# A decoder block's merged mixers: forget gates on token partitions, and a timetable with its own tick and rank for each step

## The chip, the cores and the metric

One Trainium2 chip with two dies of four cores. The kernel runs on all eight cores at once. The metric is the device time of the slowest core in microseconds.

## What is computed

A decoder block over x of 4 x 4096 x 1024. In the mixer, half of the channels go through attention of 8 heads whose logits carry a forgetting term, the other half through a gated linear recurrence (HGRN2) of 4 heads in chunks of 64 tokens. Then come cross-attention over 256 memory tokens and a gated feed-forward part with a convolution of width 3, each with a residual and a layer norm.

```python
fox_logf = log_sigmoid(ff + b_fox_f)              # ff: 8 columns of x @ w_in, one a head
c = cumsum(log_f, axis=-1)                        # attention, per head
logits = q k^T / sqrt(64) + c[query] - c[key]
out = softmax(where(key <= query, logits, -inf)) @ v

f = lb + (1 - lb) * sigmoid(z); log_f = log(f)    # recurrence, per head
k_in = (1 - lb) * sigmoid(-z)
cum = cumsum(log_f within a chunk)
o = intra-chunk scores @ v + (q * exp(cum)) @ state
state = exp(last) * state + (k * exp(last - cum))^T @ v
o = o * rsqrt(mean(o^2) + eps) * norm_g * silu(g)
x = layer_norm(ALPHA * x + concat(attention, o) @ w_out)
```

Matmul operands are bf16; sums, decays and states are f32.

## The kernel before

**Stages.** A core takes one sequence's 4,096 tokens as context and owns half of it as queries, in four blocks of 512, each owned block paired with the block ahead of it (2,048 queries and 8 more for the convolution's edge). The program has two stages: `mix` (both mixers) and `post` (the rest). The change is in `mix` alone.

**Groups, steps, pairs.** `mix` has 16 groups n = 4p + j: pair p of the attention heads with head p of the recurrence, and query block j. A group has 8j + 8 attention steps (`STEPS`), one for each tile of 128 keys, so a pair p has 80 steps, and all four 320. In a step TensorE makes two score matmuls (`pe_scores`, one a head) and eight value matmuls (`pe_values`), and ScalarE two exponentials (`act_exps`). Scores go through four PSUM banks, exponentials through eight tiles.

**Phases.** What else a group needs is cut into phases: projections of x (`k`, `vi` four times, `f` twice, `q`, `qr`, `g`), each eight matmuls of 512 columns or sixteen of 256 into PSUM bank 6 or 7 and an eviction by VectorE (phase name with `_d`); the recurrence's gates (`s1` to `s4` on ScalarE; `kf`, `kd` on POOL; the scan `sum`, `tails`, `mids`, `ktl`, `qt`, `qe` on VectorE; `ends`, `tail_e`, `e_neg`, `e_pos` on ScalarE), its turned keys (`T`), chunk scores (`sc`), states (`st`, `st_o`, `st_d`, `sb`), outputs (`ho`, `o`) and norm (`square`, `ss`, `ss_d`, `comb`, `eu`, `gain`, `mixed`); the turned attention output (`ot`); and the edge queries (`hp`, `hs`, `hx`, `hv`, `ht`). Blocks of x come by DMA from POOL's queue (`load`, two buffers `xb`).

**What sets the order.** There is no scheduler at run time. `plan` gives each phase a tick, a step's number; ticks below 0 lie ahead of the first step. Each engine's program is written by walking the ticks: on TensorE at tick t the scores of step t + 1, the phases of t, the values of t; on ScalarE the exponentials of t, then its phases; on VectorE the norm of a group that has just ended, then its phases. Queues are in order, and semaphores make one engine wait for another. `fill` puts a TensorE phase on the first tick from a wanted one at which bank 6 or else bank 7 is free. Before, a group's projections are spread evenly over 16 to 24 ticks in a fixed order, all later phases follow at fixed distances that are the same for each j, and within a tick the phases stand in the order in which they were planned, those of TensorE last.

**Forget gates.** In pair 0, `gate(b)` for each of eight blocks of 512 tokens multiplies x by the gate's 8 columns, put in three places among 96, so that heads lie on partitions (L552). ScalarE takes the logarithm (L782, L785), VectorE scans over the tokens (L912), splits the sum into three bf16 parts (`dve_split`, L892 to L899), `own` does the same for the queries' part, `turn` brings it back to tokens on partitions (L562), and VectorE adds the parts (L939 to L960). `Bk[j]`, the exponentials' bias, and `F2[j]`, the diagonal tiles' query term, come out.

## Time and profile before

| | us |
|---|---|
| three runs | 1708.16, 1710.55, 1793.67 |
| median | 1710.55 |
| profiled execution, span of the slowest core (7) | 1706.2 |
| spans of all cores | 1696.1 to 1706.2 |
| TensorE / VectorE / ScalarE / POOL busy | 1435.2 / 938.9 / 944.3 / 319.9 |

The page's times are of one profiled execution and count from its first instruction; the runs' times are of other executions. A row of a timeline gives start, length, engine, line, and in brackets how long the engine sat idle before it and what ended that.

### The profile page before, as it was taken

What the parts mean: (1) busy time and instruction counts of PE and PEld (TensorE: products, weight loads), DVE (VectorE), ACT (ScalarE), POOL (GpSimd) and SP (SyncE); (2) the same over time, 40 slices, a digit from 0 to 9 for tenths busy, and PEclk for the clock granted to TensorE, in tenths of its full rate; (3) what the DMA queues carried; (4) which work ended last, traced back from release to release, by engine and by line L of the source; (5) the groups of instructions that cost most, each with busy time, mean ns of one, the idle gap of its engine ahead of it and who ended that gap; (6) DMA issues with size and microseconds to landing.
All of it is one profiled execution on the core that took longest, in us unless ns stands there. A gap on an engine that the chain in (4) does not pass through costs nothing. (4 is left out here: it accounts for less than half of the span.)

```text
span 1706.2 us, 33471 instructions; the slowest of 8 cores (1696.1 to 1706.2 us)
## 1 busy us (share of the span) xinstructions
PE 1435.2 (84%) x10549; PEld 794.7 (47%) x10549; DVE 938.9 (55%) x1821; ACT 944.3 (55%) x1609; POOL 319.9 (19%) x365
## 2 busy tenths in 40 slices
PE   4458677887878888788778696999999999998998
PEld 1234344554545445454445353544455555553443
DVE  2555654444344444444442474348888888883344
ACT  0216556765667657666668374346876666662111
POOL 1111102111121111211211110000044444440000
PEclk8789889999889989999896798999999999999999
DMA  8142112142122321222120666111333333322323
GB/s 133 26 69 50 26 26 51 29 91 50 26 51 50 70 51 32 45 51 51 26 38 15 142 156 136 26 26 75 149 47 59 59 60 59 57 44 70 122 99 111
DMA packets 29814, 108.79 MB, mean 64 GB/s; under 512 B 3432, under 2 KB 3944, under 8 KB 24400
## 3 DMA queue, kind: packets, MB, share of 16 engines
q0 software_dynamic: 19696, 69.72, 24.6%
q1 hardware_dynamic: 9952, 36.95, 6.3%
q8 instruction: 93, 1.52, 0.4%
q14 instruction: 73, 0.60, 0.1%
HBM read 159.60 MB, written 16.78 MB: 103 GB/s over the span
## 5 line engine op out<-in xcount | busy, mean ns | idle before, releaser
L773 ACT ACTIVATE sb_PT<-ps,sb_Bk 128x512 bf16<-128x512 f32 (+3 forms) x640 | 380.9, 660 | 260.8 <-PE ps L514 201.8
L1486 PE MATMUL ps<-at_XT,at_WU 128*128 128x413 bf16 (+1 forms) x1760 | 309.1, 338 | 0.9 <-DVE at_TA L1740 0.9
L1486 PEld LDWEIGHTS ps<-at_XT,at_WU 128*128 128x128 bf16 x1760 | 171.5, 98 | 137.4 <-issue 1.3
L585 PE MATMUL ps<-sb_WA,at_xb 128*128 128x256 bf16 x1024 | 141.2, 298 | 35.9 <-DVE sb_KT L971 13.7
L1740 DVE SCALAR_TENSOR_TENSOR at_TG<-ps,sb_pp,at_TG 128x411 f32<-128x411 f32 (+1 forms) x220 | 140.9, 641 | 51.4 <-ACT at_TG L1624 51.4
L1387 POOL TENSOR_TENSOR at_H<-at_TG,at_TA 128x411 bf16<-128x411 f32 (+1 forms) x110 | 116.5, 1059 | 252.7 <-ACT at_TG L1632 252.6
L541 PE MATMUL ps<-sb_V,sb_PT 128*128 128x65 bf16 x2368 | 139.7, 201 | 26.2 <-DVE sb_On L1155 20.0
L1418 PE MATMUL ps<-at_WD,at_H 128*128 128x512 bf16 x704 | 154.9, 384 | 4.7 <-POOL at_H L1387 4.7
L541 PEld LDWEIGHTS ps<-sb_V,sb_PT 128*128 128x128 bf16 x2368 | 111.4, 102 | 75.1 <-issue 54.9
L1740 DVE SCALAR_TENSOR_TENSOR at_TA<-ps,sb_pp,at_TA 128x411 f32<-128x411 f32 (+1 forms) x220 | 139.9, 636 | 5.4 <-ACT at_TA L1624 5.4
L585 PEld LDWEIGHTS ps<-sb_WA,at_xb 128*128 128x128 bf16 x1024 | 103.9, 106 | 72.4 <-issue 52.3
L514 PE MATMUL ps<-sb_QT,sb_KT 64*128 64x512 bf16 (+3 forms) x640 | 127.0, 393 | 0.7 <-issue 0.2
L1418 PE MATMUL ps<-W,sb_A 128*128 128x512 bf16 x512 | 117.1, 383 | 0.1
L1624 ACT ACTIVATE at_TG<-ps,sb_pp 128x411 f32<-128x411 f32 (+1 forms) x110 | 76.5, 695 | 73.2 <-PE ps L1486 73.2
L1418 PEld LDWEIGHTS ps<-at_WD,at_H 128*128 128x128 bf16 x704 | 69.5, 99 | 90.1 <-issue 8.9
L576 PE MATMUL ps<-at_xb,sb_WA 128*128 128x512 bf16 x256 | 74.8, 445 | 26.0 <-ACT sb_lm L856 10.5
L984 DVE CAST sb_V<-ps 128x256 bf16<-128x256 f32 x64 | 27.3, 426 | 121.0 <-PE ps L585 120.6
L1624 ACT ACTIVATE at_TA<-ps,sb_pp 128x411 f32<-128x411 f32 (+1 forms) x110 | 76.5, 695 | 28.0 <-PE ps L1486 28.0
L1543 ACT ACTIVATE at_junk<-at_yo,at_st 128x1024 bf16<-128x1024 f32 x16 | 18.4, 1152 | 128.8 <-DVE at_st L1676 128.8
L419 POOL DMA_DIRECT2D at_xb<-xP x30 | 17.4, 582 | 330.1 <-PE ps L616 160.8
L467 POOL CAST sb_Sbf<-sb_Sal 128x512 bf16<-128x512 f32 (+1 forms) x48 | 24.2, 506 | 273.3 <-DVE sb_Sal L1099 273.2
L1418 PEld LDWEIGHTS ps<-W,sb_A 128*128 128x128 bf16 x512 | 49.6, 99 | 55.0 <-issue 2.4
(226 smaller groups left out, 2144.6 us busy)
## 6 DMA issues: line engine op xcount, KB each, us to landing
at_xb<-xP POOLq DMA_DIRECT2D x32, 1024.0 KB, 8.5
at_WU<-wslab POOLq DMA_DIRECT2D x68, 256.0 KB, 4.7
at_xin<-xn SPq DMA_DIRECT2D x16, 512.0 KB, 4.4
x2s<-at_X SPq DMA_DIRECT2D x16, 512.0 KB, 2.7
at_xo_in<-x2s SPq DMA_DIRECT2D x16, 512.0 KB, 4.3
out<-at_xo SPq DMA_DIRECT2D x16, 512.0 KB, 2.9
at_WD<-w_down POOLq DMA_DIRECT2D x22, 256.0 KB, 4.0
sb_WB<-winB POOLq DMA_DIRECT2D x4, 1024.0 KB, 12.8
```

Of the source, the lines that this page charges most:

```text
L467: e.tensor_copy(out=Sbf[:, a:b, :], in_=Sal[:, a:b, :]).then_inc(*state_b(n, k))
L514: mm = e.matmul(ps[i[x]][:, 0:512 - off], KT[p % 2][r, 128 * kt:128 * kt + 128], QT[n % 2][r, off:512], start=True, stop=not diag)
L541: mm = e.matmul(ps[4 + x][:, 65 * q:65 * q + 65], PT[(2 * t + x) % NPT][:, 128 * q - off:128 * q - off + 128], V1[p % 2][:, kt, x, :], sta ...
L576: mm = e.matmul(pt[:, :], WA[p % 2][:, c, 0:128], xb[k][:, c, :], start=(c == 0), stop=(c == NCH - 1))
L585: mm = e.matmul(pt[:, 256 * t:256 * t + 256], xb[k][:, c, 256 * half + 128 * t:256 * half + 128 * t + 128], WA[p % 2][:, c, 128:384], star ...
L773: e.activation(out=PT[no % NPT][:, 0:512 - off], in_=ps[sring.of.get((t, x), 0)][:, 0:512 - off], func=AF.Exp, scale=0.125, bias=Bk[j][:, ...
L984: e.tensor_copy(out=V1[p % 2][:, t:t + 2, :, 0:64], in_=src[:, :, 0, :].rearrange("p t (x d) -> p t x d", x=2))
L1387: e.tensor_tensor(out=H[:, i, 411 * j:411 * j + m], in0=TG[k][:, 0:m], in1=TA[k][:, 0:m], op=ALU.mult).then_inc(*gated(i, j))
L1418: mm = e.matmul(ps[i][0:n, :], lhsT, wgt[:, c, half * 512:(half + 1) * 512], start=(c == 0), stop=(c == nk - 1))
L1486: mm = e.matmul(ps[k][:, 0:w], WU[n % 4][:, c, :], XT[:, c, 411 * j:411 * j + w], start=(c == 0), stop=(c == NCH - 1))
L1624: e.activation(out=(TG if br else TA)[k][:, 0:m], in_=ps[ring.of.get(("u", i, j, br), 0)][:, 2:m + 2], func=AF.Identity, bias=pp[:, PP_CB ...
L1740: e.scalar_tensor_tensor(out=buf[:, 0:m], in0=ps[ring.of.get(("u", i, j, br), 0)][:, c0:c0 + m], scalar=pp[:, cw:cw + 1], in1=buf[:, 0:m], ...
```

## The change

The gate now multiplies with tokens on partitions: 64 matmuls of 8 columns for a pair of blocks, the x tile as weights, 4 gates instead of 8. The logarithm works on 64 columns; it is split into three bf16 parts, and the running sum over tokens is made by matmuls with triangular and all-ones matrices (`pe_gate_sums`, phase `cum`, 30 matmuls) and a carry between gates. `Bk` and the edge queries' sums come straight from it; only the diagonal term is split and turned once a gate (`turn`). The scan, the wide splits, `own` and the eight turns go.

The plan is made by `timetable()` from tables: `FILLS_AT` gives each projection and gate its tick (one set for pair 0, one for the others, four entries each), `OFF` the distance of each later phase from what it follows, for each j, and `RANK` the order within a tick on all engines. Two projections may stand in one tick, in banks 6 and 7. Since the order of users is no longer fixed, waits are written for each (`x_used` for a block's load, `once` for inputs).

```diff
+RANK = {'turn': -1, 'k': -5.25, 'vi': -3.25, 'q': 0.25, 'f': -5.5, 'hp': -5, 'qr': -0.5, 'g': -1.25, 'T': -5, 'sc': 8,
...
+    {('vi', 0, 1): -32, ('vi', 0, 0): -31.9, ('vi', 1, 1): -28, ('f', 0): -26, ('k', 0): -25, ('f', 1): -23,
...
-                        t = max(t, begin + i * length // len(todo))
...
+            t = at[key] = fill(t, HOLD.get(key[0], 1), *ph)
+            do(t + 1, ph[0] + "_d", *ph[1:])
...
+        for ph, of in CHAIN:
+            at[ph,] = at[of,] + off[ph]
+            do(at[ph,], ph, n)
...
-                for t in plan:
-                    plan[t] = sorted(plan[t], key=lambda ph: ph[0] in FILLS)
+    for t in plan:
+        plan[t] = sorted(plan[t], key=lambda ph: RANK.get(ph[0], 0))
...
+                def x_used(e, n, k):
+                    e.wait_ge(*proj_ps.past("k", n, k))
+                    e.wait_ge(*proj_ps.past("vi", n, k, 0))
+                    e.wait_ge(*proj_ps.past("vi", n, k, 1))
+                    e.wait_ge(*f_ps.past(n, k))
...
-                    e.wait_ge(*(g_ps.past(n - 1) if k else f_ps.past(n - 1, 0)))
+                    x_used(e, n - 1, k)
...
-                    for c in range(NCH):
-                        mm = e.matmul(pt[0:96, :], wff[:, c, :], xb[b % 2][:, c, :], start=(c == 0), stop=(c == NCH - 1))
-                    mm.then_inc(*gate_ps(b))
...
+                    for k in range(2):
+                        once(e, x_in[k], j)
+                        for t in range(4):
+                            i = 32 * k + 8 * t
+                            for c in range(NCH):
+                                mm = e.matmul(pt[:, i:i + 8], xb[k][:, c, 128 * t:128 * t + 128], wff[:, c, :], start=(c == 0),
+                                              stop=(c == NCH - 1))
+                    mm.then_inc(*gate_ps(j))
...
+                def pe_gate_sums(e, j):
...
+                    for g in range(3):
+                        for i in range(8):
+                            last = 11 if i < 3 else 10 if i == 3 else 9
+                            e.matmul(pt[:, 8 + 8 * i:8 * last], ones_1[:],
...
+                def dve_split(e, done, j, src, hi, mid, lo, r):
+
+                    e.tensor_copy(out=hi, in_=src).then_inc(*done("hi", j))
...
+                    e.tensor_tensor(out=carry[:], in0=pt[:, 8, :], in1=carry[:], op=ALU.add).then_inc(*carried(j))
```

TensorE at the start, group 0, before: L552 is the gate, L576 `k`, L585 `vi`, L595 `f`, L562 and L565 the turned gate sums, L602 `q`, L625 `hp`, L609 `qr`, L616 `g`, L673 the turned decayed keys (`T`).

```order
L552 MATMUL ps6<-at9_xb0_44,sb31_wff 96x512 x8
L576 MATMUL ps6<-at9_xb0_44,sb19_WA0 128x512 x8
L585 MATMUL ps6<-sb19_WA0,at9_xb0_44 128x256 x32
L595 MATMUL ps6<-at9_xb0_44,sb21_WB0 128x512 x8
...
L552 MATMUL ps6<-at10_xb1_45,sb31_wff 96x512 x8
L576 MATMUL ps6<-at10_xb1_45,sb19_WA0 128x512 x8
L585 MATMUL ps6<-sb19_WA0,at10_xb1_45 128x256 x32
L602 MATMUL ps6<-at10_xb1_45,sb21_WB0 128x512 x8
L595 MATMUL ps6<-at10_xb1_45,sb21_WB0 128x512 x8
...
L616 MATMUL ps6<-at10_xb1_45,sb21_WB0 128x512 x8
L673 MATMUL ps6<-sb2_cst,sb74_kd 128x128 x8
```

The same place in the changed kernel: L636 is the gate, L692 `f`, L682 `vi`, L645 the first of the sums, L671 `k`, L710 `qr`, L701 `q`, L779 the turned decayed keys.

```order
L636 MATMUL ps6<-sb23_wff,at8_xb0_44 128x8 x32
L636 MATMUL ps6<-sb23_wff,at9_xb1_45 128x8 x32
L692 MATMUL ps6<-at8_xb0_44,sb13_WB0 128x512 x8
L682 MATMUL ps7<-sb11_WA0,at9_xb1_45 128x256 x16
L645 MATMUL ps6<-sb26_Lg,sb2_cst 128x88 x3
...
L671 MATMUL ps7<-at8_xb0_44,sb11_WA0 128x512 x8
L692 MATMUL ps7<-at9_xb1_45,sb13_WB0 128x512 x8
L710 MATMUL ps6<-at9_xb1_45,sb13_WB0 128x512 x8
...
L728 MATMUL ps6<-sb10_xh,sb13_WB0 128x8 x24
L701 MATMUL ps7<-at9_xb1_45,sb13_WB0 128x512 x8
L779 MATMUL ps6<-sb2_cst,sb71_kd 128x128 x8
```

The second forget projection has moved from the ninth projection to the fourth, the gate reads both blocks at once, and banks 6 and 7 take turns.

VectorE in pair 2 at the first step of group 10, before: after the norm of group 9 (`On1`) come the scan of group 10 (`R3`), the key eviction of group 11 from bank 6, the copy of group 9's edge output, and group 9's output copy (`osb`).

```order
L1155 TENSOR_TENSOR sb43_On1<-ps5,sb45_rc1 128x4x64
L1029 SCALAR_TENSOR_TENSOR sb69_R3<-sb66_rmask,sb68_R2 128x1024
L971 CAST sb23_KT0<-ps6 128x512
L1110 COPY sb96_oh<-ps7 128x2
L1033 TENSOR_TENSOR sb68_R2<-sb69_R3 128x448
L1036 TENSOR_TENSOR sb68_R2<-sb69_R3 128x576
L1116 COPY sb91_osb<-ps6 128x512
```

The same place in the changed kernel.

```order
L1247 TENSOR_TENSOR sb40_On1<-ps5,sb42_rc1 128x4x64
L1202 COPY sb93_oh<-ps7 128x2
L1070 CAST sb17_V1_0<-ps6 128x4x64
L1072 CAST sb61_vt0<-ps6 128x256
L1208 COPY sb88_osb<-ps7 128x512
L1057 CAST sb15_KT0<-ps6 128x512
L1117 SCALAR_TENSOR_TENSOR sb66_R3<-sb63_rmask,sb65_R2 128x1024
```

The scan has moved behind the edge copy, the evictions and the output copy, and group 9's output comes out of bank 7.

ScalarE in pair 2, in group 11's steps, before: the chunk-end exponentials of group 12 (`el0`, which read the scan), the logarithm for group 11's norm out of bank 6 (`lm`), and the edge queries' exponential (`Ph`).

```order
L838 ACTIVATE sb81_lg0<-sb81_lg0 128x512
L814 ACTIVATE sb83_el0<-sb69_R3 128x10
L856 ACTIVATE sb93_lm<-ps6 128x512
L866 ACTIVATE sb62_Ph<-sb61_Mh 128x448
L773 ACTIVATE sb36_PT2<-ps2,sb56_Bk3 128x512
```

The same place in the changed kernel.

```order
L973 ACTIVATE sb59_Ph<-sb58_Mh 128x448
...
L963 ACTIVATE sb90_lm<-ps6 128x512
L924 ACTIVATE sb65_R2<-sb65_R2 128x1024
...
L937 ACTIVATE sb70_Ec<-sb66_R3 128x514
...
L920 ACTIVATE sb80_el0<-sb66_R3 128x10
L883 ACTIVATE sb31_PT0<-ps0,sb53_Bk3 128x512
```

The chunk-end exponentials now come two steps behind the logarithm and behind all other exponentials of their group.

## Rows read from the trace of the kernel before

**Rows 1.** Stretches of the span: start:end, length, then each engine's busy time (instructions).
```profile
core 7: us, PE busy (x) PEld busy (x) DVE busy (x) ACT busy (x) POOL busy (x), PEclk, DMA share, GB/s
0.00:120.80 120.80, 59.12 (x305) 29.22 (x305) 50.33 (x107) 18.33 (x26) 15.95 (x25) 0.83 0.49 80
120.80:351.00 230.20, 178.58 (x1664) 107.48 (x1663) 124.48 (x259) 139.05 (x229) 35.85 (x35) 0.91 0.21 38
351.00:559.30 208.30, 170.31 (x1614) 101.64 (x1613) 94.39 (x204) 134.61 (x221) 36.70 (x38) 0.91 0.28 51
559.30:764.10 204.80, 166.81 (x1617) 100.35 (x1613) 94.17 (x204) 134.74 (x221) 35.67 (x36) 0.93 0.28 50
764.10:942.40 178.30, 142.94 (x1365) 83.61 (x1362) 76.36 (x169) 125.21 (x211) 30.15 (x29) 0.84 0.18 31
942.40:1706.20 763.80, 717.43 (x3997) 372.42 (x3997) 499.13 (x879) 392.34 (x701) 165.62 (x202) 0.97 0.37 83
```
**Rows 2.** Timeline of TensorE ahead of the first score matmul (L514).
```profile
32.54 2.67 PE L595 MATMUL ps<-at_xb,sb_WB 128*128 128x512 bf16 x8 [3.52 <-DMA sb_WB<-winB]
...
59.71 1.03 PE L595 MATMUL ps<-at_xb,sb_WB 128*128 128x512 bf16 x4
...
63.27 0.74 PE L625 MATMUL ps<-sb_xh,sb_WB 128*128 128x8 bf16 x24 [1.14 <-DVE sb_ck L943]
...
68.89 1.89 PE L616 MATMUL ps<-at_xb,sb_WB 128*128 128x512 bf16 x8 [0.94 <-DVE sb_qr L1006]
79.78 1.01 PE L673 MATMUL ps<-sb_cst,sb_kd 128*128 128x128 bf16 x8 [8.99 <-POOL sb_kd L459]
...
91.02 3.62 PE L552 MATMUL ps<-at_xb,sb_wff 128*96 128x512 bf16 x8 [0.52 <-DVE sb_oh L1110]
...
120.82 0.61 PE L514 MATMUL ps<-sb_QT,sb_KT 64*128 64x512 bf16 x4
```
**Rows 3.** Groups by line, 0 to 351 us: count, busy us, mean ns, idle before.
```profile
L552 PE MATMUL ps<-at_xb,sb_wff 128*96 128x512 bf16 x64 | 23.0, 524 | 20.3 <-DMA at_xb<-xP 14.0 <-DVE sb_cqh L951 5.6 <-DVE sb_oh L1110 0.5
...
L897 DVE CAST at_G<-at_rest 32x512 bf16<-32x512 f32 x12 | 7.1, 589 | 0.2
...
L562 PEld LDWEIGHTS ps<-sb_cst,at_F 96*128 96x128 bf16 x32 | 1.8, 100 | 8.2 <-issue 8.0
```
**Rows 4.** Whom TensorE waited for in pair 0 (120.8 to 351): us, times, longest.
```profile
PE ps L585 <- DVE sb_A L1161: 5.6, 1, 5.6
...
PE ps L576 <- ACT at_spt L782: 4.5, 2, 2.4
...
PE ps L552 <- DVE sb_cqh L951: 2.1, 2, 1.2
```
**Rows 5.** Whom TensorE waited for in pair 2 (559.3 to 764.1).
```profile
PE ps L697 <- DVE sb_Sal L1099: 4.9, 3, 2.3
PE ps L541 <- DVE sb_On L1155: 4.8, 2, 2.9
PE ps L732 <- DVE sb_KT L971: 3.7, 1, 3.7
PE ps L576 <- ACT sb_lm L856: 3.5, 1, 3.5
...
PE ps L732 <- DVE sb_oh L1110: 2.4, 1, 2.4
```
**Rows 6.** Timeline of VectorE around the first of these waits.
```profile
630.71 2.29 DVE L1029 TENSOR_TENSOR_SCAN sb_R<-sb_rmask,sb_R 128x1024 f32<-128x1024 bf16 x1 [1.59 <-ACT sb_R L808]
632.92 0.67 DVE L971 CAST sb_KT<-ps 128x512 bf16<-128x512 f32 x1
```
**Rows 7.** Timeline of ScalarE around the wait on the logarithm (L856).
```profile
734.27 0.22 ACT L814 ACTIVATE sb_el<-sb_R 128x10 f32<-128x10 f32 x1 [1.40 <-DVE sb_R L1029]
734.41 0.60 ACT L856 ACTIVATE sb_lm<-ps 128x512 f32<-128x512 f32 x1
...
735.37 1.26 ACT L773 ACTIVATE sb_PT<-ps,sb_Bk 128x512 bf16<-128x512 f32 x2
```
**Rows 8.** Whom TensorE waited for from 884 to 942.4 us (group 15's own steps).
```profile
PE ps L541 <- DVE sb_On L1155: 4.7, 1, 4.7
```

More of the change, by code:

```diff
@@ L404, in take, with once @@
                     return ps[b]
+                seen = set()
+                def once(e, signal, *event):
+                    if (signal, event) not in seen:
+                        seen.add((signal, event))
+                        e.wait_ge(*signal.past(*event))
                 def go(e, phases, t):
@@ new lines, in pe_gate @@
+                def pe_gate(e, j):
+                    pt = take(e, ("gate", j), gate_z, j)
+                    once(e, wff_in)
+                    for k in range(2):
[6 more added lines that the diff above has]
+                    mm.then_inc(*gate_ps(j))
@@ new lines, in pe_gate_sums @@
+                def pe_gate_sums(e, j):
+                    pt = take(e, ("cum", j), carried, j)
+                    once(e, cst_in)
+                    e.wait_ge(*split.past(j))
+                    for g in range(3):
+                        e.matmul(pt[:, 0:88], cst[:, C_TO:C_TO + 128], Lg[:, g].rearrange("p t h -> p (t h)"), start=(g == 0), stop=False,
+                                 skip_group_check=True)
+                    for g in range(3):
+                        for i in range(8):
+                            last = 11 if i < 3 else 10 if i == 3 else 9
+                            e.matmul(pt[:, 8 + 8 * i:8 * last], ones_1[:],
+                                     Lg[:, g, i, :].unsqueeze(1).broadcast_to([128, last - i - 1, 8]), start=False, stop=False,
+                                     skip_group_check=True)
+                        mm = e.matmul(pt[:, 80:88], cst[:, C_NL:C_NL + 128], Lg[:, g, 3, :], start=False, stop=(g == 2),
+                                      skip_group_check=True)
+                    mm.then_inc(*cum_ps(j))
@@ L703, in pe_sums @@
                         e.wait_ge(*kdT_sb.past(n))
+                        for i in range(4):
+                            once(e, proj, "vi", n, i // 2, i % 2)
                     for s in ((0, 2), (4, 6), (8,))[k]:
@@ new lines, in dve_gate @@
+                def dve_gate(e, j):
+                    e.wait_ge(*gate_ps.past(j))
+                    if j:
+                        e.wait_ge(*split.past("r", j - 1))
+                    e.tensor_tensor(out=gz[:], in0=bank("gate", j)[:, 0:64].rearrange("p (t h) -> p t h", h=8),
+                                    in1=pp[:, PP_BF:PP_BF + 8].unsqueeze(1).broadcast_to([128, 8, 8]), op=ALU.add).then_inc(*gate_z(j))
+                def dve_split(e, done, j, src, hi, mid, lo, r):
+                    e.tensor_copy(out=hi, in_=src).then_inc(*done("hi", j))
+                    e.wait_ge(*done.past("hi", j))
+                    e.tensor_tensor(out=r, in0=src, in1=hi, op=ALU.subtract).then_inc(*done("r", j))
+                    e.wait_ge(*done.past("r", j))
+                    e.tensor_copy(out=mid, in_=r).then_inc(*done("mid", j))
+                    e.wait_ge(*done.past("mid", j))
+                    e.tensor_tensor(out=lo, in0=r, in1=mid, op=ALU.subtract).then_inc(*done(j))
```

511 lines of the change are left out of this document (247 added, 264 removed), and 47 rows, old and new, of tables (FILLS_AT, OFF).

## The prediction

> **What bounds the kernel now.** I read the stages first, then who TensorE waits for in each, then the timelines around the longest waits. [rows 1] cut the execution at the first score matmul (120.8 us), at the first score of each further head pair (351.0, 559.3, 764.1), and at the end of the mixers (942.4). The rest, 763.8 us, is cross-attention and the feed-forward part, which the change doesn't touch. In pairs 1 and 2 TensorE is busy 170.3 of 208.3 and 166.8 of 204.8 us; ScalarE 134.6 and 134.7, VectorE some 94. So TensorE is the nearest bound, and what lies over its work is 38 us of idle time a pair. In pair 0 the idle time is 230.2 - 178.6 = 51.6 us and VectorE has 124.5 us of work, 30 more than in pair 2: that is the forget gates' share. Ahead of the first score TensorE works only 59.1 of 120.8 us. The reader is to see three things: a start made of latencies, a first pair with an extra load on VectorE, and steady pairs with 18% idle.
>
> The waits in the steady pairs are few and long [rows 5]: single waits of 3.7, 3.5 and 2.4 us. [rows 6] show the first: VectorE reaches the scan of group 10 (630.71), waits 1.59 us for ScalarE ahead of it, scans for 2.29 us, and only then evicts the key projection from bank 6, for which TensorE's output matmuls of group 9 are waiting. [rows 7] show the second: ScalarE stands 1.40 us in front of the chunk-end exponentials, which need the scan, and behind them is the logarithm that frees bank 6 for the next key projection. Both are an in-order queue that meets one late step; they are not a shortage of any engine. The third has the scan of group 9 ahead of the copy of the halo output on VectorE.
>
> **The change part by part.** The sum is made against the span of 1706.2 us; the median of the runs is 4.4 us over it, which I add at the end.
>
> 1. *The start, to the turn of the decayed keys.* Before, the first forget projection waits until its weights land (32.54), the second one ends at 59.71 + 1.03 = 60.74, and the turn starts at 79.78 [rows 2], 19.0 us later, 9.0 of them a plain wait. In the new order the gate alone runs ahead of 32.5, so three projections that used to fill that wait come after it, which the count below contains. But the second forget projection is now the fourth projection where it was the ninth. Three projections at the half rate that 91.02 shows (3.62 us for eight matmuls of 512), the sums, one eviction wait of 0.94 and one projection at 1.89 [rows 2] end it at 32.5 + 10.9 + 1.5 + 0.9 + 1.9 = 47.7; plus the same 19.0 us is 66.7. The row of work ahead of the turn says the same: eleven projections at 1.89 (20.8), 5.2 for the three slow ones, four eviction waits (3.8; two banks alternate now where all went to bank 6), halo, turns and sums 2.9, in all 32.7, or 65.2. So the turn is some 13 us earlier.
>
> 2. *From there to the first score.* 41.0 us before, of which the recurrence of group 0 alone holds TensorE from 79.78 to 91.02 [rows 2], mostly waiting. Now nine projections of group 1 stand between its pieces: 17.0 us, plus the gate 2.0, the sums 1.5, six eviction waits 5.6, and of the 11.2 us of recurrence I leave 5, in all 31. First score at about 98: **-23 us** with part 1. Bounds: -10 if the whole recurrence stays uncovered and the half clock lasts; -33 if the banks never wait.
>
> 3. *Gates on tokens.* A gate was 8 matmuls of 512 columns for each 512 tokens (23.0 us for all eight [rows 3], the cold ones at 3.62). It becomes 64 matmuls of 8 columns for 1,024 tokens, each with its own weights. The nearest row is the halo projection: 24 matmuls of 8 columns, each with own 128x128 weights, in 0.74 us, 31 ns each [rows 2], so 2.0 us a gate; double that at half clock. The 30 sum matmuls are bounded by 31 ns and twice that: 0.9 to 1.9. So on TensorE the gate work is about even in pair 0. Three projections that stood inside the pair now run ahead of it: **-6 us** (0 to -9). Against this change speaks a rule: the Trainium skill, TensorE: Matmul & The Clock Gate, section LDWEIGHTS, has a load take its columns over 1.2 GHz, 107 ns for 128 columns. By it 64 loads are 6.8 us a gate, an estimate, if nothing hides them; the load's own duration agrees (100 ns [rows 3]).
>
> 4. *VectorE in pair 0.* Two scans, three splits over 512 columns (the casts of one step of them alone sum to 7.1 us [rows 3]) and the turned copies go; 16 instructions on 8 to 512 columns come for each 1,024 tokens. No row shows those; between nothing and the 0.67 us of an eviction [rows 6] they are 0 to 11 us, and I take 4, near the small ones. So most of the 30 us excess goes. What it delays on TensorE is named by three rows: the copy of A behind the split (5.6), ScalarE's gate (4.5), the turned columns (2.1) [rows 4]: **-12 us** (0 to -30, the whole excess).
>
> 5. *Ticks and ranks in pairs 1 and 2.* The order puts group 10's scan behind the output copy and the key eviction, gives group 9's output matmuls bank 7, moves the chunk-end exponentials behind the logarithm, and puts the halo output's copy ahead of the scan. So 3.7 + 3.5 + 2.4 = 9.6 us of a pair go [rows 5]; 4.9 us on the state recurrence and 4.8 on the normalized outputs stay, being chains of their own. What is late next is ScalarE: seven ticks a pair now hold two projections, so 43 of 80 are without one where 36 were, and such a tick is paced by its two exponentials (1.26 us [rows 7]). That is at most 9 us a pair; I cost it at nothing, since ScalarE is busy only 66% and can run ahead. **-19 us** for both pairs (+18 to -40, half the idle).
>
> 6. *Pair 3.* The same two waits without the halo one, about 6 us, and the last group's scan and exponentials leave its own 32 steps, where TensorE waits once for 4.7 us for the outputs' norm [rows 8]: **-9 us** (0 to -20).
>
> 7. *Clock.* Granted 0.91, 0.91 and 0.93 in pairs 0 to 2 [rows 1]. Two levels make that 14 to 18% of the time at 1.2 GHz, so 15 to 20 us of a pair are lost to it. It falls after waits; with about a quarter of the waits gone I take a quarter of that in each of three pairs: **-12 us** (0 to -25).
>
> DMA: a block's next load now waits for all its users instead of the last by the old order, and still has at least 5 ticks ahead of its first user. POOL's other steps queue behind it, but at those ticks its users are done. I cost it at nothing; uncovered it would be a few microseconds at the two weight loads inside the pairs.
>
> Sum: -23 - 6 - 12 - 19 - 9 - 12 = -81; 1706.2 - 81 + 4.4 = **1630 us**.
>
> **The rivals.**
> *The waits only move* (17%). Every queue stays in order, so another late step may take the place of the scan. Then parts 5 to 7 give nothing: 1670 us. For it: half of a pair's idle time is in shorter waits that no row of the list stands out with, and the double ticks bring new bank conflicts. Against: each long wait has one named blocker, and the order moves that one.
> *More comes out* (21%). The four pairs hold 163 us of idle time [rows 1]. If half of it goes instead of the 40 counted, 42 us more: 1588 us. For it: no engine is above 85% in a pair.
> *Slower* (7%). One mechanism: in the 24 ticks with two projections TensorE issues no scores for some 3.8 us, ScalarE has one step's exponentials (1.26 us) to do, and idles for 2.5 us: 61 us. With parts 5 to 7 gone too, 1630 + 61 + 40 = 1731 us. It decides if ScalarE can't make the time up in the emptier ticks, that is if it is near 90% busy; it is at 66% [rows 1], which speaks against it.
> *Uncovered weight loads* (5%). If each of the 64 loads of a gate costs the 100 ns of the row instead of 31, four gates cost 26 us instead of 8: 1648 us. The Trainium skill's rule in part 3 would have it so. The halo row, with the same loads, speaks against it.
>
> **How the numbers follow.** The forecast has 50%. The range must leave out no more than 2 in 10: it takes in the forecast with its bounds, the rival of the moved waits and most of the better one, and leaves out the slower one: 1585 to 1688. A measurement of this kernel tells 2%, 34 us, from no change: the border is 1676. All but a few in a hundred of the forecast, the better case and the weight loads lie below it, and a little over half of the moved waits: 80% faster, 13% the same, 7% slower.
>
> **What would show it.** First score near 98 us (before 120.8), the first turn of the decayed keys near 66. A gate of 64 matmuls in 2 to 4 us. VectorE in pair 0 near 100 us. In pairs 1 and 2 the waits on the key eviction and on the logarithm at most 1 us each, idle near 28 us, each pair near 195 us. The forecast is wrong if ScalarE's waits for scores appear behind the double ticks, if a load's landing ends a wait of TensorE, or if the sums of the idle stay and only their names change.

## The result and the profile after

The changed kernel takes 1530.2 us (median of four runs, 1525.87 to 1665.29) against 1709.36 for the kernel before on the same chip. The ratio is 0.8946 (95% interval 0.8928 to 0.8964), some 180 us less. The forecast was 1630 with a range of 1585 to 1688: right in the direction, outside the range, the gain less than half of what came. Ratios here and below leave out runs in which the cores of one die showed a lower granted clock, so a median over all runs can lie above what its ratio gives, and the rows of run 2, whose profiled execution was such a one, are from a core of the other die. A time in us given behind a ratio is the ratio times the median of the kernel before on the same chip.

The profiled execution has its slowest core at 1529.2 us. These are its stretches, cut at the same events as [rows 1]: length, each engine's busy time with its instructions, then the granted clock of TensorE.

```profile
core 1: us, PE busy (x) PEld busy (x) DVE busy (x) ACT busy (x) POOL busy (x), PEclk, DMA share, GB/s
0.00:96.00 96.00, 53.34 (x480) 32.65 (x481) 32.79 (x87) 16.78 (x25) 13.04 (x24) 0.93 0.62 93
96.00:286.20 190.20, 168.01 (x1770) 103.22 (x1766) 101.51 (x231) 130.21 (x223) 36.48 (x35) 0.92 0.26 45
286.20:453.30 167.10, 156.15 (x1619) 96.25 (x1615) 96.99 (x204) 132.31 (x221) 39.59 (x40) 1.00 0.35 63
453.30:621.50 168.20, 156.06 (x1616) 96.04 (x1615) 97.13 (x204) 132.52 (x221) 35.61 (x37) 1.00 0.35 63
621.50:767.40 145.90, 132.23 (x1370) 79.43 (x1368) 76.20 (x165) 123.97 (x211) 27.97 (x28) 0.93 0.22 42
767.40:1529.20 761.80, 715.92 (x3997) 372.03 (x3997) 499.79 (x881) 391.03 (x701) 165.40 (x202) 0.97 0.36 84
```

Against [rows 1], in us:

| stretch | forecast | measured | idle of TensorE | busy of TensorE |
|---|---|---|---|---|
| start | -23 | -24.8 | -19.0 | -5.8 |
| pair 0 | -22 | -40.0 | -29.4 | -10.6 |
| pair 1 | -13.5 | -41.2 | -27.0 | -14.2 |
| pair 2 | -13.5 | -36.6 | -25.9 | -10.8 |
| pair 3 | -9 | -32.4 | -21.7 | -10.7 |
| rest | 0 | -2.0 | | |

(The forecast's 12 us for the clock are spread over pairs 0 to 2.) The columns to look at are the first and the clock: pairs 1 and 2, whose work did not change, lost 71% and 68% of their idle time, and their clock is 1.00, so next to nothing of them is left at 1.2 GHz. Their TensorE is now busy 93% of the time.

The largest waits of TensorE in pair 2 answer to [rows 5]: engine, line, what it waited for, us in all, times, longest.

```profile
PE ps L719 <- issue: 1.3, 1, 1.3
PE ps L623 <- ACT sb_PT L883: 1.3, 5, 0.3
PE ps L850 <- DVE sb_vt L1072: 1.3, 1, 1.3
PE ps L850 <- ACT sb_osq L957: 1.3, 1, 1.3
```

None of the five names of [rows 5] is left, neither the three that the prediction took away (key eviction, logarithm, halo output) nor the two that it let stand (state, normed outputs).

The start, on TensorE, answers to [rows 2].

```profile
14.29 0.99 PE L636 MATMUL ps<-sb_wff,at_xb 128*128 128x8 bf16 x32 [14.29 <-DMA at_xb<-xP]
25.58 1.00 PE L636 MATMUL ps<-sb_wff,at_xb 128*128 128x8 bf16 x32 [10.30 <-DMA at_xb<-xP]
32.66 3.57 PE L692 MATMUL ps<-at_xb,sb_WB 128*128 128x512 bf16 x8 [6.08 <-DMA sb_WB<-winB]
...
42.46 1.89 PE L692 MATMUL ps<-at_xb,sb_WB 128*128 128x512 bf16 x8 [0.94 <-DVE sb_KT L1057]
...
61.03 0.61 PE L779 MATMUL ps<-sb_cst,sb_kd 128*128 128x128 bf16 x8 [0.49 <-DVE sb_gh L1108]
...
86.28 1.75 PE L636 MATMUL ps<-sb_wff,at_xb 128*128 128x8 bf16 x64
...
96.00 0.61 PE L596 MATMUL ps<-sb_QT,sb_KT 64*128 64x512 bf16 x4
```

First score at 96.0 (98 forecast), the turn of the decayed keys at 61.0 (66 to 67 forecast), its wait of 9.0 us shrunk to 0.5, a gate's 64 matmuls in 1.75 to 1.99 us (2.0).

### The profile page after: what moved, and what is told of

Same layout as the page of the kernel before. It is cut to its first block and busy times, and to the rows that moved or that the text cites. A ratio compares the mean times of both kernels' runs of the same rounds, so it can differ in the third digit from the quotient of the medians.

```text
span 1529.2 us, 34281 instructions; the slowest of 8 cores (1510.1 to 1529.2 us)
## 1 busy us (share of the span) xinstructions
PE 1381.7 (90%) x10837; PEld 779.6 (51%) x10837; DVE 904.4 (59%) x1771; ACT 926.8 (61%) x1601; POOL 318.1 (21%) x365
## 3 DMA queue, kind: packets, MB, share of 16 engines
q8 instruction: 96, 1.57, 0.4%
## 5 line engine op out<-in xcount | busy, mean ns | idle before, releaser
L883 ACT ACTIVATE sb_PT<-ps,sb_Bk 128x512 bf16<-128x512 f32 (+3 forms) x640 | 376.8, 661 | 128.9 <-PE ps L596 93.6
L623 PEld LDWEIGHTS ps<-sb_V,sb_PT 128*128 128x128 bf16 x2368 | 107.1, 99 | 60.1 <-issue 37.8
L682 PE MATMUL ps<-sb_WA,at_xb 128*128 128x256 bf16 x1024 | 127.4, 281 | 10.7 <-DMA at_xb<-xP 4.2
L682 PEld LDWEIGHTS ps<-sb_WA,at_xb 128*128 128x128 bf16 x1024 | 99.9, 101 | 37.0 <-issue 21.9
L1766 DVE SCALAR_TENSOR_TENSOR at_yo<-at_xo_in,ps 128x512 f32<-128x512 f32 x32 | 22.0, 688 | 95.0 <-PE ps L1512 95.0
L692 PE MATMUL ps<-at_xb,sb_WB 128*128 128x512 bf16 x256 | 66.0, 404 | 10.5 <-DMA sb_WB<-winB 6.1
L1535 PE MATMUL ps<-at_XT,at_WU 128*128 128x411 bf16 (+1 forms) x320 | 58.7, 344 | 11.8 <-DMA at_WU<-wslab 11.8
```

Source lines behind the costliest of these rows:

```text
L623: mm = e.matmul(ps[4 + x][:, 65 * q:65 * q + 65], PT[(2 * t + x) % NPT][:, 128 * q - off:128 * q - off + 128], V1[p % 2][:, kt, x, :], sta ...
L682: mm = e.matmul(pt[:, 256 * t:256 * t + 256], xb[k][:, c, 256 * half + 128 * t:256 * half + 128 * t + 128], WA[p % 2][:, c, 128:384], star ...
L692: mm = e.matmul(pt[:, :], WB[p % 2][:, c, 0:128], xb[k][:, c, :], start=(c == 0), stop=(c == NCH - 1))
L883: e.activation(out=PT[no % NPT][:, 0:512 - off], in_=ps[sring.of.get((t, x), 0)][:, 0:512 - off], func=AF.Exp, scale=0.125, bias=Bk[j][:, ...
L1535: mm = e.matmul(ps[i][:, 0:w], WU[n % 4][:, c, :], XT[:, c, c0:c0 + w], start=(c == 0), stop=(c == NCH - 1))
L1766: e.scalar_tensor_tensor(out=yb[0:n, cs], in0=r[0:n, cs], scalar=ALPHA, in1=ps[ring.of.get(("y", ln, t, half), 0)][0:n, :], op0=ALU.mult, ...
```

## The experiments

Unless said otherwise an experiment starts from the changed kernel and touches only pairs 1 to 3, whose instructions are the same before and after; only their order differs.

**1. The gates alone.** All tables back to the old timetable, in pair 0 too.

```diff
-FILLS_AT = [{('vi', 0, 1): -32, ('vi', 0, 0): -31.9,
+FILLS_AT = [{('k', 0): -32, ('vi', 0, 0): -31, ('vi', 0, 1): -29,
...
+OFF = 8 * [{'lg': 2, 's1': 1, 's2': 1, 's3': 1, 's4': 1, 'kf': 1, 'sum': 1,
...
-        plan[t] = sorted(plan[t], key=lambda ph: RANK.get(ph[0], 0))
+        plan[t] = sorted(plan[t], key=lambda ph: ph[0] in FILLS)
```

> The forget gates of the changed kernel (tokens on partitions, sums by a matmul), with the old timetable everywhere: the old ticks of the projections, one set of distances, projections at the back of each tick; two projections of group 3 stand two ticks later so that the order holds together. It tells how much of the 179 us the gates alone bring. The prediction's theory (its steps 1 to 4): the start, the gates' TensorE work and VectorE's 23 us of freed time in pair 0 are worth 23 + 6 + 12 = 41 us, so about 1668 us, with VectorE near 100 us in pair 0. Rival, the timetable does it: the gates only take work off VectorE, which was no bound, and the waits of the first pair stay; then at most 15 us of gain, 1695 us or more, and the waits for VectorE in pair 0 keep at least two thirds of their 51 us.

Ratio 0.9834 (0.9816 to 0.9851), 1680 us by it: 28 of the 180 us, between the 1668 of the prediction's theory and the 1695 of its rival. Start and pair 0 of its trace:

```profile
0.00:112.70 112.70, 57.46 (x421) 30.56 (x421) 34.22 (x84) 14.05 (x22) 16.03 (x25) 0.79 0.53 85
112.70:321.20 208.50, 175.47 (x1836) 107.74 (x1835) 98.83 (x231) 135.02 (x225) 35.09 (x33) 0.92 0.22 42
```

Pair 0 gains 21.7 us, with VectorE at 98.8 us, as forecast. That is close to the prediction's 6 + 12 + 4 for the gates, VectorE and that pair's share of the clock, but the parts differ: 18.6 us of it are idle time, 3.1 busy time. Of the three waits that the prediction named there (5.6, 4.5 and 2.1 us, [rows 4]) only 0.6 us is left. The start gains 8.1; the other 16.7 of its 24.8 come only with the new timetable, and so do 18 more in pair 0.

**2. Old order in pairs 1 to 3.** The base for what follows (the old ranks hold from tick 62 on, that is in the last 18 steps of pair 0 too).

```diff
+FILLS_AT = [{('k', 0): -32, ('vi', 0, 0): -31, ('vi', 0, 1): -29, ('f', 0): -27,
...
+            ] + FILLS_AT[4:]
+OFF = 4 * [{'lg': 2, 's1': 1, 's2': 1, 's3': 1, 's4': 1, 'kf': 1, 'sum': 1,
...
+            ] + OFF[4:]
-        plan[t] = sorted(plan[t], key=lambda ph: RANK.get(ph[0], 0))
+        plan[t] = sorted(plan[t], key=lambda ph: (ph[0] in FILLS) if t >= 62 else RANK.get(ph[0], 0))
```

> The changed kernel with the old ticks, distances and ranks in head pairs 1 to 3; start and pair 0 as changed. It is the base for the next runs and tells whether the gains of the stages add. Stages that add: what pairs 1 to 3 gained between the two traces, 41 + 37 + 32 = 110 us, is lost again, so about 1640 us, the first score stays at 96 us and pair 0 at 190 us, pairs 1 and 2 go back to 205 to 208 us with 20 to 35 us of half clock each. Rival, stages are coupled (pair 0's end or its clock lives on pair 1's plan): pair 0 also grows by 10 us or more, 1650 or more; or pairs 1 to 3 keep a part because the first pair leaves them ahead: 1625 or less.

Ratio 0.9603 (0.9587 to 0.9619), 1640 us. Pairs 1 and 2 on core 1:

```profile
284.00:491.50 207.50, 169.72 (x1616) 101.69 (x1613) 94.21 (x204) 134.45 (x221) 37.13 (x38) 0.91 0.30 51
491.50:699.70 208.20, 169.53 (x1617) 101.94 (x1613) 94.86 (x204) 134.40 (x221) 36.65 (x38) 0.92 0.30 51
```

They are back at 38 us of idle time each, as before the change, while the first score (95.9) and pair 0 (188.1) stay as in the changed kernel. The stages add: the order of pairs 1 to 3 alone is worth 112 us.

**3. Only the named waits taken out of that old order.**

```diff
-        plan[t] = sorted(plan[t], key=lambda ph: (ph[0] in FILLS) if t >= 62 else RANK.get(ph[0], 0))
+        plan[t] = sorted(plan[t], key=lambda ph: (1 if ph[0] in FILLS else 0.5 if ph[0] in ("sum", "ends") else 0)
+                         if t >= 62 else RANK.get(ph[0], 0))
```

> As the run with the old timetable in pairs 1 to 3, but in their ticks the scan of the decays and the chunk-end exponentials stand behind everything else that VectorE and ScalarE have in the same tick. It takes away just the waits that the prediction named (3.7, 3.5 and 2.4 us, once a group). The prediction's theory, that these few waits are what the new order is worth and the rest is fixed: 9.6 us a pair, some 25 to 30 us below the run with the old timetable, and half of that again if the clock follows. Rival, many short waits on the two banks at the latency of an in-order queue: what waited there waits at the next late step, at most 3 us a pair, so within 9 us of the run with the old timetable, and idle time in pair 2 stays above 30 us.

Ratio 0.9587 (0.9568 to 0.9607), 1638 us: 3 us in three pairs, inside the interval. Waits in pair 2 of run 2 (L853 is the output matmuls, L683 a key projection, L694 a value projection):

```profile
PE ps L853 <- DVE sb_KT L1069: 4.0, 1, 4.0
PE ps L683 <- ACT sb_lm L975: 3.5, 1, 3.5
PE ps L694 <- DVE sb_KT L1069: 2.6, 2, 2.2
PE ps L853 <- DVE sb_oh L1214: 2.6, 1, 2.6
```

The same pair of run 3 (L815 is the state, L635 the values of attention):

```profile
PE ps L694 <- DVE sb_KT L1069: 5.0, 3, 2.6
PE ps L815 <- DVE sb_Sal L1203: 4.9, 3, 2.3
PE ps L635 <- DVE sb_On L1259: 4.7, 2, 2.9
PE ps L694 <- DVE sb_osb L1220: 3.4, 1, 3.4
...
PE ps L683 <- ACT sb_lm L975: 1.8, 1, 1.8
```

The wait of the output matmuls for the halo copy is in no row, that for the key eviction is 0.5 us, and the logarithm's has halved: 7.8 us less. In their place the value projections wait for the evictions of a key projection and of the outputs, 5.8 us more. The pair's idle time is 37.3 us against 38.7 in run 2. The prediction's method, to name the longest waits and count them as won, falls here.

**4, 5, 6, 8. Projections, distances, ranks.** Four kernels with the new ranks: old distances (4), old ticks of the projections (5), the ranks alone (8), and all new but the norm's distances (6). In 5 the norm's distances and those of the chunk scores stay old, since with the new ones the steps wait in a circle; so 6 is its counterpart, up to the chunk scores.

```diff
 # 4
+OFF = 4 * [{'lg': 2, 's1': 1, 's2': 1, 's3': 1, 's4': 1, 'kf': 1, 'sum': 1,
...
 # 5
+FILLS_AT = [{('k', 0): -32, ('vi', 0, 0): -31, ('vi', 0, 1): -29, ('f', 0): -27,
...
+PART = {'o': 2, 'o_d': 1, 'square': 1, 'ss': 1, 'ss_d': 1, 'comb': 1, 'eu': 1, 'gain': 1, 'mixed': 1, 'sc_d': 1, 'sc': 0}
+OFF = [{k: PART.get(k, d[k]) for k in d} for d in OFF[:4]] + OFF[4:]
 # 6
+PART = {'o': 2, 'o_d': 1, 'square': 1, 'ss': 1, 'ss_d': 1, 'comb': 1, 'eu': 1, 'gain': 1, 'mixed': 1}
+OFF = [{k: PART.get(k, d[k]) for k in d} for d in OFF[:4]] + OFF[4:]
```

> The changed kernel with the new ticks of the projections and the new ranks, but the old distances between the steps of a recurrence, in pairs 1 to 3. Theory that the placement of the projections is nearly all (they stand two at a tick and cover the latencies of norm and recurrence): within 20 us of the changed kernel, 1530 to 1550, idle time in pair 2 under 17 us. Theory that the distances are the cure (a step is asked for only when it can be there): 1590 or more, with the waits of the recurrence back at 4 to 5 us each. Theory that only the two together do it: between, about 1570.

> New distances and ranks in pairs 1 to 3, but the projections at their old ticks, one at a tick; the distances from the output matmuls to the mixed output and around the chunk scores stay old too, since the steps wait in a circle with the new ones there. The counterpart of the run with new projections and old distances (1630 us, 10 below the run with all old). Theory that the distances are the cure by themselves: 1560 or less, idle time in pair 2 under 20 us. Theory that either half alone leaves the waits, since a step that comes later must find a free bank and the projections must fill what it leaves: 1600 to 1640, idle time in pair 2 above 28 us.

> The changed kernel with the old distances of the norm alone in pairs 1 to 3 (output matmuls, square, sums of squares, combination, gain, mixed output); all else new. It asks whether each wait has its own distance or the plan holds only as a whole. Each its own: what comes back is the waits of the outputs, at most 4 us a pair with as much again by the clock, 1528 to 1555. As a whole: bank waits of other steps come back too, 1570 or more.

> The new ranks within a tick alone in pairs 1 to 3; ticks of projections and distances old. The prediction counted on ranks for two of its three named waits. Prediction's theory: 10 us a pair less than with all old (1640), about 1612. Rival: order within a tick matters little while the steps' ticks are what makes them late: 1630 to 1648.

| new ranks, and | projections old | projections new |
|---|---|---|
| distances old | 0.9521 (8): 1627 us | 0.9542 (4): 1630 us |
| distances new but the norm's | 0.9516 (5): 1626 us | 0.9255 (6): 1581 us |
| distances new | not tried | 0.8946: 1529 us |

All intervals are within 0.0024 to both sides. The ranks give 13 us of the 112. On top of them the new projections alone give nothing more, the new distances alone nothing more; together they give 46 us, and with the norm's distances 98. So 4 came out as the theory of the distances had it, 5 refuted that they do it by themselves, 6 is what was expected if the plan holds only as a whole (1570 or more), and 8 fell between its two theories. Whether projections and distances need the new ranks too was not tried. What each half leaves can be read from pair 2. With old distances and new projections (4) the state (L806) and the chunk scores (L790) wait most:

```profile
PE ps L806 <- DVE sb_Sal L1194: 6.0, 4, 1.9
PE ps L790 <- ACT sb_kdT L954: 5.0, 4, 2.2
```

With new distances and old projections (5) the state (L813) waits less, and the key and value projections (L681, L692) wait for evictions:

```profile
PE ps L681 <- DVE sb_R L1095: 4.3, 1, 4.3
PE ps L813 <- DVE sb_Sal L1201: 3.1, 2, 1.7
...
PE ps L692 <- DVE sb_osb L1218: 2.8, 1, 2.8
```

The wait for the normed outputs, 4.7 in runs 2 and 3, is in no row of run 4 and is 0.7 in run 5: either half takes it. The state's is 6.0 in 4, 3.1 in 5 and in no row of the changed kernel: for the state it takes both.

**7, 12. One distance back.** The turn of attention's outputs (7), the state (12).

```diff
 # 7
+PART = {'ot': 2, 'ot_d': 1, 'hs': 6, 'hv': 5}
+OFF = [{k: PART.get(k, d[k]) for k in d} for d in OFF[:4]] + OFF[4:]
 # 12
+PART = {'st': 2, 'st_o': 1, 'st_d': 1, 'sb': 1, 'st2': 1, 'ho': 1}
+OFF = [{k: PART.get(k, d[k]) for k in d} for d in OFF[:4]] + OFF[4:]
```

> The changed kernel, but in pairs 1 to 3 the turn of the normed outputs of attention stands again two ticks behind a group's last step (and the turn's and the halo's ticks of pair ends as before), where the change set 2 to 9. The prediction said that the waits for the norm, 4.8 us in pair 2, would stay. If this distance is what took them away: 4 to 5 us of waits for the normed outputs a pair come back, 12 to 15 us in three pairs and up to as much again by the clock, 1540 to 1555. If they went by something else (a faster norm, freer VectorE): 1525 to 1533.

> The changed kernel with the old distances of the state's three steps and of the halo's output in pairs 1 to 3; all else new. The prediction said that the waits for the state, 4.9 us in pair 2, would stay. If these distances took them away by themselves: 5 us of waits a pair come back and up to as much by the clock, 1543 to 1558. If the plan as a whole did: 1570 or more. If the freed VectorE did: 1525 to 1533.

Ratios 0.9116 (0.9095 to 0.9137) and 0.9172 (0.9158 to 0.9186): 29 and 39 us lost again, 53 with the norm (6). The three sum to 121, more than the 102 that all distances together cost (4 against the changed kernel), so they do not add; that they share their cover is the likely reading, not a shown one. In 12 the state's wait is back as expected, and the time, 1567 us by the ratio, lies between what was expected if these distances act by themselves (up to 1558) and if the plan does as a whole (1570 or more):

```profile
PE ps L807 <- DVE sb_Sal L1195: 4.0, 3, 1.6
```

In 7 the size came a little above what was expected and the name was wrong: no wait for the normed outputs returns; the values of attention (L627) wait for the exponentials, and the state (L803) for the eviction of a value projection.

```profile
PE ps L627 <- ACT sb_PT L887: 3.9, 8, 1.9
PE ps L803 <- DVE sb_vt L1076: 2.3, 1, 2.3
```

**9, 10, 11. Attempts at a better plan.** The start's waits filled (9), the three longest waits of pair 0 moved away (10), both (11).

```diff
 # 9
+FILLS_AT[4].update({('k', 0): -62, ('vi', 0, 0): -61, ('vi', 0, 1): -56, ('vi', 1, 0): -55})
 # 10
+FILLS_AT[7].update({('vi', 0, 1): 28, ('q',): 31})
+FILLS_4 = {('vi', 1, 1): -25.95, ('q',): -24}
         table, off = FILLS_AT[0 if p else 4:][j], OFF[0 if p else 4:][j]
+        if n == 4:
+            table = {**table, **FILLS_4}
 # 11: both, and
+OFF[6]['ss'] = 2
```

> The changed kernel with four projections of group 0 (keys of the first block, three of the four for the values) ahead of or right behind the gate's matmuls, where TensorE waits from 15.3 to 24.6 and from 26.6 to 32.7 us for the second block and the second weights while the first block and the first weights are there from 19.3. If the work ahead of the first recurrence sets the start: 1.9 + 3.65 + 1.9 = 7.4 us less of it, first score at 89 instead of 96, about 1522. If the latencies of the first recurrence behind the second forget projection set it, what is taken out ahead of it counts only up to that projection (at 42 to 44 us): first score at 92 to 95, 1525 or more.

> The changed kernel, in pair 0 with three moves against its three longest remaining waits: the output gate's query projection of group 3 changes places with a value projection (it waited 1.2 us for its block), a value projection of group 4 goes two ticks later (2.75 us for its block) and the query projection of group 4 a tick earlier, out of the way of the state's turn (2.6 us). Theory that a wait costs its own length and the half clock behind it (each of the three is followed by a stretch of 3.4 to 6.8 us at half clock): 6.5 us of waits and as much again, pair 0 at 178 to 182 instead of 190, about 1518. Rival, waits move to the next late step: pair 0 stays at 185 to 190, 1525 to 1532.

> The two edits above together, and the sums of squares of group 2 a tick later (a wait of 1.3 us for the squares). If they add: 1510 to 1515. If what is won at the start or in pair 0 is lost again at another step: 1522 or more.

Ratios 0.8951 (0.8931 to 0.8971), 0.9010 (0.8996 to 0.9023) and 0.8997 (0.8984 to 0.9010): the first the same as the changed kernel, the others some 10 us slower. Both rivals held in what they say, not in their size. In 9 the four projections do run from 18.9 on, but the second forget projection stands at 42.82 as before (42.46), and the first score is at 97.0 where 92 to 95 was expected. The wait comes back further on, ahead of the output gate's projection:

```profile
18.92 3.57 PE L674 MATMUL ps<-at_xb,sb_WA 128*128 128x512 bf16 x8 [18.92 <-DMA sb_WA<-winA]
...
53.48 3.57 PE L722 MATMUL ps<-at_xb,sb_WB 128*128 128x512 bf16 x8 [4.21 <-DVE sb_KT L1060]
```

The idle time of its start does fall, from 42.7 to 36.8 us, but the busy time rises from 53.3 to 60.2: the projections at 18.92 and 53.48 run at half clock, 3.57 us for eight matmuls that take 1.89 elsewhere. What the move wins in waiting the clock takes back.

In 10 the three waits (6.5 us) are gone, but pair 0 takes 195.3 us, above the 185 to 190 expected: ahead of a forget projection of group 4 one wait is longer than any of them, 5.46 us, with half clock behind it (3.57 us for the eight matmuls):

```profile
220.49 3.57 PE L698 MATMUL ps<-at_xb,sb_WB 128*128 128x512 bf16 x8 [5.46 <-ACT sb_kdT L957]
```

None of the three beats the changed kernel.

**13 to 16. What a wait costs by the clock.** The four keep the changed kernel's order to the last instruction. GpSimd fills a scratch tile at ticks of pairs 1 and 2, and TensorE waits for it: never (13), 16 times (14), four times for four fills in a row (15), 31 times for a small fill (16).

```diff
+PAUSES = range(83, 236, 10)
...
+    for t in PAUSES:
+        do(t, "pause", t)
...
+                def pool_pause(e, t):
+                    if t > PAUSES[0]:
+                        e.wait_ge(*paused.past(t - PAUSES.step))
+                    e.wait_ge(*s_ps.past(t + 1, 1))
+                    e.memset(pz[:], 1.0).then_inc(*paused(t))
...
+                def pe_pause(e, t):
+                    e.wait_ge(*paused.past(t))
```

> The changed kernel with a fill of a scratch tile (128 x 1024) on GpSimd at 16 ticks of pairs 1 and 2, for which nobody waits. Control for the next three: if GpSimd's extra work costs nothing, 1525 to 1535 as the changed kernel, no half clock in pairs 1 and 2. Rival: GpSimd's fills slow VectorE or come before the steps that GpSimd has on the path (decayed keys, copies of the state): 1540 or more.

> The same fills, and TensorE waits for each: 16 waits of one fill (some 1 to 2 us) in pairs 1 and 2, every 10 ticks, order unchanged. Theory that the clock follows the idle time: the waits' own length (16 to 32 us, as the trace then shows it) and again a third to a whole of it, since waits of this length were followed by 3.4 to 6.8 us of half clock in pair 0; half clock of 20 to 60 us in the two pairs together, 1555 to 1580. Theory that the new order itself keeps the clock: the waits' length alone and no half clock. Theory that waits are absorbed (TensorE has slack behind them): less than half their length.

> The same number of fills, four in a row at 4 ticks: 4 long waits (4 to 8 us each) in pairs 1 and 2, so about the same sum of waits as with 16 short ones. If each wait draws one stretch of half clock whatever its length, the long ones cost less beyond their own length: half clock of 15 to 30 us and a cost of 1.1 to 1.5 times the waits. If the clock follows the sum of idle time: as much half clock as with the 16.

> 32 waits for a fill of 64 elements (some 0.6 to 1 us each, 19 to 32 us in all) in pairs 1 and 2, every 5 ticks. It is the regime of the steady pairs before, many waits of less than 1 us. If only waits of over about 1 us count for the clock: no half clock, cost equal to the waits. If every idle microsecond counts: 20 us of half clock or more.

Pairs 1 and 2 of 13, then of 14, 15 and 16:

```profile
282.80:453.30 170.50, 157.80 (x1616) 96.71 (x1613) 95.18 (x204) 132.56 (x221) 46.89 (x48) 0.99 0.34 61
453.30:621.30 168.00, 156.18 (x1616) 96.09 (x1613) 95.33 (x204) 132.88 (x221) 43.04 (x45) 1.00 0.35 64
```

```profile
283.50:468.30 184.80, 158.31 (x1594) 97.73 (x1613) 94.73 (x204) 133.25 (x221) 47.02 (x48) 0.97 0.31 57
468.30:661.50 193.20, 165.00 (x1597) 100.58 (x1615) 94.46 (x204) 133.61 (x221) 45.24 (x45) 0.92 0.31 56
```

```profile
282.90:465.80 182.90, 162.50 (x1617) 99.56 (x1615) 96.76 (x204) 133.14 (x221) 47.10 (x48) 0.94 0.31 58
465.80:647.90 182.10, 161.27 (x1614) 98.71 (x1613) 96.77 (x204) 133.03 (x221) 45.24 (x45) 0.95 0.32 59
```

```profile
281.60:463.10 181.50, 160.98 (x1615) 98.33 (x1613) 94.59 (x204) 133.30 (x221) 38.80 (x54) 0.97 0.31 57
463.10:640.90 177.80, 158.85 (x1616) 97.59 (x1613) 94.84 (x204) 133.46 (x221) 38.61 (x53) 0.98 0.34 62
```

| | ratio | both pairs | idle | busy | at half clock, from the granted clock |
|---|---|---|---|---|---|
| 13 control | 0.8952 | 338.5 | 24.5 | 314.0 | 3 |
| 14 short | 0.9192 | +39.5 | +30.2 | +9.3 | 42 |
| 15 long | 0.9111 | +26.5 | +16.7 | +9.8 | 40 |
| 16 tiny | 0.9068 | +20.8 | +15.0 | +5.9 | 18 |

(A clock of 0.97 over 184.8 us is 2 x 0.03 x 184.8 = 11 us at half clock. Run 14 lacks some 40 matmul records, so its idle is somewhat too high and its busy time too low.) The control costs nothing, so the fills by themselves are free here. In 15 the four waits are these, 19.0 us in all:

```profile
PE ps L855 <- POOL sb_pz L568: 9.7, 2, 4.9
PE ps L637 <- POOL sb_pz L568: 9.3, 2, 4.6
```

They cost 27 us in the time (0.9111 against 0.8952 at 1708 us), 1.4 times their length. Of 14's, 12 are named, 24.1 us; four more, 5.7 us, stand where the other fills are due and are put down to the exponentials. The 29.8 us cost 41, again 1.4 times. Two of 14's waits are as long as 15's, 4.6 us each; the other fourteen are 1.4 to 1.7 us. In 16 all 31 waits are named, 22.4 us, 0.7 on average. They cost 20 us: part of them is absorbed, since the idle time rises by only 15.0, and the clock puts 6 on top.

Which waits the clock answered to shows behind each of them. In 16 the same 32 matmuls of a value projection stand behind a wait of 0.65 us and, later in pair 1, behind one of 1.80:

```profile
344.66 3.65 PE L693 MATMUL ps<-sb_WA,at_xb 128*128 128x256 bf16 x32 [0.65 <-POOL sb_pz L565]
...
388.66 6.47 PE L693 MATMUL ps<-sb_WA,at_xb 128*128 128x256 bf16 x32 [1.80 <-POOL sb_pz L565]
```

Pair 2 has the same two: 3.65 us behind 0.65, 6.43 behind 1.81. The two waits of 1.8 us, and a third place behind a wait of 1.57 us for the state, hold all of 16's half clock in the two pairs. Behind each of the other 29 waits for a fill, 0.5 to 0.9 us long, the granted clock of the next 3 us is 1.00. In 14 the clock falls behind both waits of 4.6 us, behind a wait of 2.27 us for a block of x, and behind five of the fourteen of 1.4 to 1.7 us; behind eight of these it stays at 1.00, and the last one stands in a stretch that was at half clock already. In 15 it falls behind all four.

So with the same instructions in the same order the clock falls where TensorE is made to wait, and the theory that the new order keeps the clock up by itself falls. That every idle microsecond counts falls too: the 29 short waits of run 16 brought no half clock, as its other theory had it. So run 16 doesn't show that the many short waits of the steady pairs before cost any clock.

## Why the prediction was wrong

*Steps 1 and 2, the start: the sum held, by two misses that cancel.* 24.8 us for 23. The turn of the decayed keys comes 18.8 us earlier (79.78 to 61.03) where some 13 were forecast: the second forget projection ends at 44.4 instead of 47.7, and the 9.0 us of wait, kept in the forecast, shrank to 0.5. From the turn to the first score 6 us went where 10 were forecast. And the part belongs mostly to the ticks: the gates alone give 8.1 (run 1).

*Step 3, the gates: the price held.* 1.75 us a gate where 2.0 were taken from the halo row. The rival of uncovered weight loads falls. By the rule of the Trainium skill, TensorE: Matmul & The Clock Gate, section LDWEIGHTS, 64 loads of 128 columns would be 6.8 us, an estimate. The trace after agrees with the length of one load (96 ns the median of the gates' 256) and not with the sum: load and matmul together take 1.75 us / 64 = 27 ns a pair, and 64 loads of 96 ns would be 6.1 us, so loads overlap each other and the matmuls. The step's 6 us, three projections that run ahead of the pair, are the new timetable's: TensorE is busy for 178.6 us in pair 0 before, 175.5 in run 1 and 168.0 in the changed kernel.

*Step 4, VectorE: held in kind.* 101.5 us in pair 0, about 100 forecast, and the waits that it named all but went. That its 12 us, with steps 3 and 7, made 22 and run 1 gave 21.7 is luck in part: run 1 has 18.6 us less of idle time and lacks step 3's projections.

*Step 5, ticks and ranks in pairs 1 and 2: the step that failed.* It counted 9.6 us of idle a pair from three named waits and let the state's and the norm's waits stand, "being chains of their own". 27.0 and 25.9 us went. Two things were wrong in it. First, the three waits were not worth their length: with two of them taken out and the third halved the gain is 1 us a pair (run 3), because the next late step of an in-order queue takes their place. The rival that the waits only move was right for the edit that the prediction had in mind. Second, the change is not that edit. A distance does not shorten a chain; it asks for its result later, and the projections at the new ticks fill the time between. The state's wait is there again with its old distances alone (run 12) and with all old distances (run 4); the norm's is gone with either half. For the time neither half does anything alone (runs 4, 5 and 8 within 4 us of each other, the two together 46 us better). The prediction read the tables for what they do to three waits, and not for the one thing that all of them change, how far each use stands behind its source. For the same reason the sum has no term for the new ticks in pair 0, which brought 18 of its 40 us.

The same step's fear that ScalarE would be late behind double ticks did not come true: in pair 2 TensorE waits 1.3 us for its exponentials, and ScalarE's own waits for scores fell from 63.0 to 32.0 us.

*Step 6, pair 3:* 9 forecast, 32.4 measured; of TensorE's idle 35.4 us, 21.7 went. The edits of runs 2 to 8 cover pairs 1 to 3 together, so that the mechanism is the same here is likely, not shown apart. The 4.7 us of [rows 8] fell to 1.2, as the step had it.

```profile
PE ps L623 <- DVE sb_On L1247: 1.2, 1, 1.2
```

*Step 7, the clock:* 12 forecast for pairs 0 to 2; 25 measured in pairs 1 and 2 alone and 11 more in pair 3, as lower busy time of the same instructions. The price per wait was about right: 4 us of clock to 9.6 of idle a pair, 0.42; measured 25.0 to 52.9 in pairs 1 and 2, 0.47; forced at unchanged order 0.59 (run 15), 0.39 (run 16) and 0.31 (run 14, too low for its missing records). It was too small because the idle time of step 5 was. So step 5's term is the largest part of the miss: 53 us of idle instead of 19 in pairs 1 and 2, and the clock behind it. Of the 96 us by which the span fell beyond the sum (177 against 81), 51 are in pairs 1 and 2, 23 in pair 3 and 18 in pair 0.

*The loads of x,* costed at nothing: one of the prediction's own signs of being wrong, a load's landing that ends a wait of TensorE, did appear. In pair 0 three waits end so, 2.8, 1.4 and 1.2 us, where the kernel before has none on a load there. The longest:

```profile
PE ps L682 <- DMA at_xb<-xP: 2.8, 1, 2.8
```

*The rival "more comes out"* had the right sign and stopped at half of the idle time, without the clock that goes with it; with 0.47 us for each of its 42 it would have said 1568.

What stays open: how to free the changed kernel's pair 0, which keeps 22 us of idle and 0.92 of clock where pairs 1 and 2 have 11 and 12 and 1.00. Its half clock stands behind five waits: two for blocks of x (2.75 and 1.35 us) and three of 2.62, 1.33 and 1.28. The moves of runs 10 and 11 made it worse, and between two cores of the profiled execution the pair differs by 8 us (181.9 and 190.2). How the distances of the gates' chain alone would do was not tried.

## What to carry to other kernels

On in-order queues a wait in the list of waits can be a symptom of the plan: here removing the longest by itself moved 1 us a pair, and moving three others away made the kernel slower. Price a new order by whether every use stands a chain's latency behind its source and whether there is independent work to fill that time, and test both halves together, as either alone measured zero here. In this kernel a microsecond of TensorE's idle time cost 0.4 to 0.6 us more by the clock, but not evenly: look behind which waits the clock falls, and take out the long ones first.

## What was not expected of the hardware

Where the clock falls shows behind the single waits, not in their sum. In run 16, 29 waits of 0.5 to 0.9 us left the granted clock at 1.00, and two of 1.8 us nearly doubled the time of the 32 matmuls behind them. In run 14 waits of 1.4 to 1.7 us were followed by half clock in five of 13 places, so waits well below those of [rows 5] can bring it. The Trainium skill, TensorE: Matmul & The Clock Gate, section A second HAM failure mode: psum-queue depth-cycling, has a kernel whose short idle times between groups of matmuls, with banks cycled, were enough to make the clock swing between its two levels. Run 14 agrees in part, by those five places; run 16 shows no swing behind its 29 shortest waits.

Four waits of 4.7 us (run 15) brought about as much half clock as all of run 14, 40 and 42 us, for 19.0 us of waiting against 29.8: to lump the waiting together did not spare the clock.
